# Modulation halves over three projections, roots ahead of product and shift, and two-bank logarithms and copies in a hybrid encoder layer

## The diff under test

- The twelve modulation halves move from batch 1's projection to four in each of batches 1, 2 and 3, one every fourth tile; each load is issued three iterations ahead of its use.
- `s3` goes ahead of `s1` on VectorE, and `roots` ahead of `shift` on GpSimd, with `gain` ahead of `root`.
- The 48 weight casts run in the projections of batches 1, 2 and 3.
- `logs` and `evacuate` take two PSUM banks in one instruction; the waits of `pv` follow.
- Seven instead of nine tiles' moments lie inside the attention stage.
- The loads of x and its product for the next batch, of x for the residual, and of the feed-forward weights move in their queues, and the waits ahead of the feed-forward part move to the instructions that need them.

The waits moved into `empty` and away from before it are cut.

```diff
--- before.py
+++ after.py
@@ -34,7 +34,7 @@
-MOMENTS_AT = (64, 66, 68, 70, 70, 73, 74, 74, 77)
+MOMENTS_AT = (64, 66, 68, 69, 71, 73, 74)
@@ -345,7 +345,7 @@
                 q.wait_ge(T.d_wah, 16 * (h + 1))
-                q.wait_ge(T.v_qkT, NT + h + 1)
+                q.wait_ge(T.v_qkT, NT * (h // 4 + 1) + h % 4 * 4 + 1)
                 for kk in range(8):
@@ -383,8 +383,8 @@
                     i.then_inc(T.p_in, 1)
-                    if name == "K" and NT + 2 <= g < NT + 14:
-                        ada_half(g - NT - 2)
+                    if name == "K" and g >= NT and g % 4 == 2:
+                        ada_half((g - NT) // 4)
@@ -399,8 +399,8 @@
                     q.wait_ge(T.v_ada, {1: 5}.get(g, 6) if g > 0 else 4)
-                if NT <= g <= NT + 12:
-                    q.wait_ge(T.v_adh, g - NT)
+                if g >= NT:
+                    q.wait_ge(T.v_adh, (g - NT + 3) // 4)
                 for c in range(8):
@@ -473,8 +473,8 @@
-                        q.wait_ge(T.v_ev, 4 * (un - 1) + 2 * t + hh + 1)
-                        q.wait_ge(T.a_nrm, 5 * (un - 1) + 2 * t + hh + 1)
+                        q.wait_ge(T.v_ev, 4 * (un - 1) + 2 * hh + 2)
+                        q.wait_ge(T.a_nrm, 5 * (un - 1) + 2 * hh + 2)
                     for c, (key, lo, z) in enumerate(jobs):
@@ -709,10 +709,10 @@
                 q.wait_ge(T.v_y, un)
-                for a in range(2):
-                    cs = slice(512 * a, 512 * a + 512)
-                    e.activation(out=lz[0:64, cs], in_=pp[64:128, a, :], func=AF.Ln).then_inc(T.a_nrm, 1)
-                    e.activation(out=lz[64:128, cs], in_=pp[0:64, 2 + a, :], func=AF.Ln).then_inc(T.a_nrm, 1)
+                e.activation(out=lz[0:64, :].rearrange("p (a x) -> p a x", a=2), in_=pp[64:128, 0:2, :], func=AF.Ln
+                             ).then_inc(T.a_nrm, 2)
+                e.activation(out=lz[64:128, :].rearrange("p (a x) -> p a x", a=2), in_=pp[0:64, 2:4, :], func=AF.Ln
+                             ).then_inc(T.a_nrm, 2)
...
@@ -974,10 +974,10 @@
                 q.wait_ge(T.v_y, un)
-                for a in range(2):
-                    cs = slice(512 * a, 512 * a + 512)
-                    e.tensor_copy(out=o_sb[0:64, cs], in_=pp[0:64, a, :]).then_inc(T.v_ev, 1)
-                    e.tensor_copy(out=o_sb[64:128, cs], in_=pp[64:128, 2 + a, :]).then_inc(T.v_ev, 1)
+                e.tensor_copy(out=o_sb[0:64, :].rearrange("p (a x) -> p a x", a=2), in_=pp[0:64, 0:2, :]
+                              ).then_inc(T.v_ev, 2)
+                e.tensor_copy(out=o_sb[64:128, :].rearrange("p (a x) -> p a x", a=2), in_=pp[64:128, 2:4, :]
+                              ).then_inc(T.v_ev, 2)
@@ -1041,15 +1041,16 @@
                 for it in range(NT + 2):
+                    if 0 <= it - 2 < NT:
+                        s3(b * NT + it - 2)
                     if (0 if b == 0 else 1) < it < NT:
...
                     if 0 <= it - 2 < NT:
-                        s3(b * NT + it - 2)
                         scale_k(b * NT + it - 2)
...
                         ada(it)
-                    if b == 1 and 4 <= it < 16:
-                        ada_half(it - 4)
+                    if b > 0 and it % 4 == 0 and it > 0:
+                        ada_half(4 * b + it // 4 - 5)
                     if 0 <= it - 3 < NT:
@@ -1093,12 +1094,11 @@
                     residual(b, i)
-                    if b + 1 < NB and i in (9, 12):
-                        s1((b + 1) * NT + (i - 9) // 3)
+                    if b + 1 < NB and i in (10, 13):
+                        s1((b + 1) * NT + (i - 10) // 3)
                     if b + 1 == NB and i in (3, 5):
...
-            a3_over(q, NB - 1)
             q.wait_ge(T.a_z, NB * 13)
...
@@ -1148,8 +1149,7 @@
                 q.wait_ge(T.p_adh, h)
-                if h == 0:
-                    q.wait_ge(T.a_yc, NT)
+                q.wait_ge(T.a_yc, NT * (h // 4 + 1))
                 c0 = 3 * D + 256 * h
@@ -1251,6 +1251,8 @@
                 for it in range(NT + 2):
+                    if 0 <= it - 2 < NT:
+                        roots(b * NT + it - 2)
                     if (0 if b == 0 else 2) <= it < NT:
@@ -1262,14 +1264,12 @@
                     if 0 <= it - 2 < NT:
-                        roots(b * NT + it - 2)
+                        gain(b * NT + it - 2)
                     if (0 if b == 0 else 1) <= it and it + 1 < NT:
                         root(b * NT + it + 1)
-                    if 0 <= it - 2 < NT:
-                        gain(b * NT + it - 2)
-                    if b == 1 and 3 <= it < 15:
-                        load_ada_half(it - 3)
-                    if b > 1 and it >= 2:
+                    if b > 0 and it % 4 == 1 and it < 16:
+                        load_ada_half(4 * b + it // 4 - 4)
+                    if b > 0 and it >= 2:
@@ -1279,10 +1279,6 @@
                 a1_over(q, b)
-                if b == 0:
-                    for m in range(16):
-                        q.wait_ge(T.p_pv, 4 * m + 4)
-                        precast(m)
                 group(b, 0)
@@ -1293,12 +1289,12 @@
                         group(b, 3)
-                    if b + 1 < NB and i == 9:
+                    if b + 1 < NB and i == 12:
                         root((b + 1) * NT)
-                    if b + 1 < NB and i == 11:
+                    if b + 1 < NB and i == 13:
                         root((b + 1) * NT + 1)
-                    if b + 1 < NB and i in (12, 15):
-                        shift((b + 1) * NT + (i - 12) // 3)
+                    if b + 1 < NB and i >= 14:
+                        shift((b + 1) * NT + i - 14)
                     if b + 1 == NB and i in (6, 8):
...
@@ -1500,19 +1494,19 @@
                         store_mod(it)
-                    if b == 1 and 3 <= it < 15:
-                        bias_half(it - 3)
-                    if b == 1 and 4 <= it < 16:
-                        store_mod_half(it - 4)
+                    if b > 0 and it % 4 == 2 and it < 16:
+                        bias_half(4 * b + it // 4 - 4)
+                    if b > 0 and it % 4 == 0 and it > 0:
+                        store_mod_half(4 * b + it // 4 - 5)
                     if b == 0 and 10 <= it < 14:
...
                 load_E(b, 1)
+                transpose_u(b, 0)
                 v_places_free(q, b)
                 load_V(b, 0)
-                transpose_u(b, 0)
                 q.wait_ge(T.g_qb, (b + 1) * NT)
@@ -1556,26 +1550,24 @@
                     load_w("u", 1)
-                    load_w("g", 3)
                 for i in range(NT):
                     store_x1(b * NT + i)
-                    if X2AHEAD <= i + 5 < NT:
-                        load_x2(b * NT + i + 5)
+                    if X2AHEAD <= i + 4 < NT:
+                        load_x2(b * NT + i + 4)
                     if b + 1 < NB and i in (1, 5, 9, 13):
                         load_w_in(b, (3, 4, 1, 0)[i // 4])
-                    if b + 1 == NB and i in (1, 5, 9, 13):
-                        z_done(q, b, i + 2)
-                        if i == 1:
-                            q.wait_ge(T.g_z, 3 * b + 3)
-                        load_w(("d", "g", "u", "d")[i // 4], (1, 2, 2, 2)[i // 4])
+                    if b + 1 == NB and i in (5, 9, 13):
+                        z_done(q, b, i - 2)
+                        q.wait_ge(T.g_z, 3 * b + 3)
+                        load_w(("d", "g", "u")[i // 4 - 1], (1, 2, 2)[i // 4 - 1])
                     if b + 1 < NB and i == 3:
...
                         load_x((b + 1) * NT + i // 2 - 2)
-                    if b + 1 < NB and i in (11, 13):
-                        load_x((b + 1) * NT + (i - 7) // 2)
+                    if b + 1 < NB and i in (12, 14):
+                        load_x((b + 1) * NT + (i - 8) // 2)
                     if b + 1 == NB and i == 8:
@@ -1584,11 +1576,16 @@
+            load_w("d", 2)
+            load_w("g", 3)
+            q.wait_ge(T.p_O, 2 * NB * NT)
+            for kind, g in (("u", 3), ("d", 3), ("g", 4), ("u", 4)):
+                load_w(kind, g)
             a3_over(q, NB - 1)
+            load_x1(1)
             load_gate_f(0)
-            for kind, g in (("u", 3), ("d", 3), ("g", 4), ("u", 4), ("d", 4), ("g", 5), ("u", 5), ("d", 5)):
+            for kind, g in (("d", 4), ("g", 5), ("u", 5), ("d", 5)):
                 load_w(kind, g)
-            load_x1(1)
             for blk in range(NBLK):
```

More of the change, by code:

```diff
@@ L803, in empty @@
                     q.wait_ge(T.d_o[1], 16 * blk)
+                    stored(q, NB - 1, (4, 5))
                     e.activation(out=ot[1][:, n * 512:(n + 1) * 512], in_=pp[:, 2 + n, :],
@@ L807, in act_program @@
             q.wait_ge(T.a_z, NB * 13)
-            stored(q, NB - 1, (4, 5))
             for J in range(NBLK * NFF):
@@ L1108, in empty @@
                     q.wait_ge(T.d_o[0], 16 * blk)
+                    stored(q, NB - 1, (4,))
```

## The computation

```python
mod = jax.nn.silu(c) @ w_ada[l] + b_ada[l]
shift_m, scale_m, gate_m, shift_f, scale_f, gate_f = split(mod, 6)
h = rms_norm(x, g_mix) * (1 + scale_m) + shift_m
a, g, q, k, v = split(h @ w_in, [512, 1024, 1536, 2048])
y_conv = silu(layer_norm(depthwise_conv(a * sigmoid(g)) + b_dw))
y_att = dilated_attention(rms_norm(q, g_q), rms_norm(k, g_k), v)   # 3 patterns, ALiBi, weighted by their denominators
x = x + gate_m * (concatenate([y_conv, y_att]) @ w_out)
h = rms_norm(x, g_ffn) * (1 + scale_f) + shift_f
x = x + gate_f * ((silu(h @ w_gate) * (h @ w_up)) @ w_down)
```

## Where the time went without the edit

| | |
|---|---|
| median of 3 runs | 3597.48 us (3592.63 to 3968.52) |
| the profiled execution's own time | 3593.49 us |
| its span on the slowest core | 3592.5 us |
| spans of the 8 cores | 3563.6 to 3592.5 us |
| TensorE matmul busy | 3220.0 us (90%) |
| VectorE, ScalarE, GpSimd busy | 37%, 36%, 31% |
| chain that ended last | PE 64%, DMA 9%, VectorE 9%, GpSimd 7%, issue 6% |

### Its profile

How to read it: one execution, slowest core, us unless ns; L and a number is a source line. 1 busy time by engine, 2 the same in 40 slices (tenths; PEclk the granted TensorE clock), 3 DMA queues, 4 the chain that set the end, 5 groups by cost and what they waited for, 6 DMA issues and landing times.

```text
span 3592.5 us, 67975 instructions; the slowest of 8 cores (3563.6 to 3592.5 us)
## 1 busy us (share of the span) xinstructions
PE 3220.0 (90%) x25616; PEld 2127.3 (59%) x25616; DVE 1333.3 (37%) x2184; ACT 1284.0 (36%) x2191; POOL 1122.2 (31%) x855
## 2 busy tenths in 40 slices
PE   2877876788898879988899999999999999999998
PEld 0435532345344644454577777777777777777776
DVE  1565743346654565557322222222222222222221
ACT  1336632247444754477222222222222222222221
POOL 2551454421575056705121222212121221212121
PEclk7999997899999999999999999999999999999999
DMA  9448763344845565468711112111121112211110
GB/s 178 103 120 170 171 209 79 70 100 117 265 115 125 131 215 147 103 145 256 210 54 36 54 36 75 47 45 54 36 71 36 56 40 54 71 37 54 36 54 30
DMA packets 313105, 359.73 MB, mean 100 GB/s; under 512 B 202280, under 2 KB 257176, under 8 KB 308816
## 3 DMA queue, kind: packets, MB, share of 16 engines
q1 hardware_dynamic: 286928, 317.36, 31.5%
q0 software_dynamic: 25856, 38.02, 7.3%
HBM read 270.55 MB, written 117.01 MB: 108 GB/s over the span
## 4 chain that ended last, share of the span: by engine, by line
PE 64%; DMA 9%; DVE 9%; POOL 7%; issue 6%; ACT 3%; SPq 2%; DVEq 0%; POOLq 0%; another core or an unknown queue 0%; ACTq 0%
PE pp L334 63%; POOL s_small L1181 3%; DMA s_wah<-w_ada 2%; DVE s_t L891 2%; DMA s_xt<-x 2%; ACT s_PT L704 2%; POOL s_hb L1172 1%; DMA x1s<-s_xt 1%; DMA s_wa<-w_ada 1%; DVE s_cv L995 1%; DVE s_tq L928 1%; SPq L1475 1%; DMA s_UT<-s_Us 1%; DVE s_Us L911 1%; DVE s_o_sb L980 1%
## 5 line engine op out<-in xcount | busy, mean ns | idle before, releaser
L1116 DVE TENSOR_TENSOR s_actT<-pp,s_sgB 128x256 bf16<-128x256 f32 x704 | 295.7, 424 | 1265.2 <-ACT s_sgB L813 1206.8
L334 PE MATMUL pp<-s_h2T,s_wg 128*128 128x256 bf16 x5632 | 732.5, 273 | 4.4 <-DVE s_xt L1020 4.4
L334 PE MATMUL pp<-s_h2T,s_wu 128*128 128x256 bf16 x5632 | 732.0, 273 | 0.0
L334 PE MATMUL pp<-s_wd,s_actT 128*128 128x512 bf16 x2816 | 723.2, 379 | 9.1 <-DVE s_actT L1116 9.1
L813 ACT ACTIVATE s_sgB<-pp 128x256 f32<-128x256 f32 x704 | 269.6, 383 | 1275.5 <-PE pp L334 1171.1
L334 PEld LDWEIGHTS pp<-s_h2T,s_wg 128*128 128x128 bf16 x5632 | 552.1, 98 | 219.3 <-issue 5.4
L334 PE MATMUL pp<-s_w_in_sb,s_hT 128*128 128x512 bf16 x2560 | 597.4, 391 | 54.3 <-DVE s_qkb L920 47.7
L334 PEld LDWEIGHTS pp<-s_h2T,s_wu 128*128 128x128 bf16 x5632 | 552.3, 98 | 65.0
L334 PEld LDWEIGHTS pp<-s_w_in_sb,s_hT 128*128 128x128 bf16 x2560 | 250.4, 100 | 372.0 <-issue 111.6
L334 PEld LDWEIGHTS pp<-s_wd,s_actT 128*128 128x128 bf16 x2816 | 275.5, 98 | 192.8 <-issue 10.2
L1248 POOL TENSOR_TENSOR s_hbB<-s_t1B,s_modm 128x1024 bf16<-128x1024 f32 x64 | 150.3, 2348 | 736.3 <-DVE s_t1B L1030 736.3
(11 more groups left out here) (115 smaller groups left out, 3046.0 us busy)
## 6 DMA issues: line engine op xcount, KB each, us to landing
s_xt<-x SPq DMA_DIRECT2D x128, 512.0 KB, 6.9
x1s<-s_xt SPq DMA_DIRECT2D x64, 512.0 KB, 8.3
s_x1b<-x1s SPq DMA_DIRECT2D x32, 1024.0 KB, 6.2
out<-s_ot SPq DMA_DIRECT2D x64, 512.0 KB, 3.1
vscr<-s_v_sb SPq DMA_DIRECT2D x128, 192.0 KB
s_V<-vscr SPq DMA_DIRECT2D x32, 768.0 KB, 8.5
s_w_in_sb<-wib SPq DMA_DIRECT2D x12, 1024.0 KB, 8.9
s_V<-vscr SPq DMA_DIRECT2D x48, 192.0 KB, 4.4
```

The lines of the kernel that those rows point to most:

```text
L334: return e.matmul(o, lhsT=l, rhs=r, start=st, stop=sp, skip_group_check=True)
L1116: e.tensor_tensor(out=actT[J % 5][:], in0=pp[:, 4 + J % 4, 256:512], in1=sgB[J % 2][:], op=ALU.mult).then_inc(T.v_act, 1)
```

## On the chip

Run time went up by 3.5%.

The changed kernel is slower. Against the kernel before its time is 1.0353 times as long, 95% interval 1.0323 to 1.0383: 3718.98 us in its profiled execution against 3593.49 us. Its median over all 4 runs, 3765.35 us, contains two in which one die ran at a lower clock and took longer; times and ratios in this document are of runs without that, unless a run is named with its time. The forecast was 3458 us.

What follows compares the result with a forecast made beforehand. The prediction took TensorE to be the limit in the projection stages. Its terms, -97, -30, -12 and zero for unit ends, summed to -139 us, giving 3458 us, range 3420 to 3500.

Steps and rivals of the forecast that it cites:

- with the reduction and the root ahead of product and shift they overlap, and TensorE sets the pace: Projections: new order on VectorE and GpSimd removes TensorE's idle 0.8 us a tile on some 38 of 48 tiles, -30 us.
- the halves' waits: Batch 1's projection: TensorE waits twelve times for a modulation half's weight load; loading three tiles ahead covers it, -97 us.
- attention 0: Batch 0's attention: loses its weight casts to later projections and wins back about half of its slowness, -12 us.
- the 12% that the prediction named: Batch 0's attention: the stage was said to be some 12% slow because of its weight casts.
- the half's own cost: Projections: each modulation half's own matmuls still take about 1 us, subtracted from the 109 us removed.
- Unit ends at zero: Attention unit ends: two-bank logarithms and copies save fixed cost but release the first bank later; with moved moments, zero.
- Its way to a slower kernel, 3610 us: Projections and unit ends: loads queue behind casts (78 us), 32 units wait longer (45 us), other gains lost; slower, chance 0.02.

## Afterwards

### Why the prediction was wrong

The prediction said faster, 3458 us; the kernel took 3719 us, 3.5% slower than before. The main cause is the new order of work in the projections, the sums and roots ahead of the x product and the shift. That order alone, put into the kernel before, made it 4.8% slower (ratio 1.0483, interval 1.0437 to 1.0530), and putting only the order back in the changed kernel brought it to 0.9815 of the kernel before.

- **The step that failed: "with the reduction and the root ahead of product and shift they overlap, and TensorE sets the pace", worth -30 us.** It looked at one loop, the release of K's bank, and took the shift out of it. It did not ask what shift and product would now wait for. They belong to the tile two ahead of the roots, and in the kernel before they ran without waiting for the K matmuls of the tile whose roots follow; the chain from root to root, 10.54 us in batch 2's projection, held no matmul. Behind the sums and roots they wait for those matmuls, and the transposes of the next tile, which TensorE runs ahead of the next Q and K, wait for the shift. So a closed chain, a ring, runs through TensorE, ScalarE, VectorE and GpSimd: shift, transposes, Q and K matmuls, K's square, sums, roots, and the next shift. The changed kernel's chain shows it at 14.5 to 15.8 us a tile, and TensorE waiting 198.3 us for the shift against 37.0 before. The measured price of the order is 174 us when it is added to the kernel before, and about 190 us are won when it is taken out of the changed one; the forecast was -30 us. With the root's 2.93 us power replaced by a 0.22 us multiplication (which leaves out the root of Q's and K's normalisation), and the order left as it is, the kernel took 3476 us, 243 us less than the changed one.
- **Neither engine's half of the order is the harmless one.** With GpSimd's order alone put back in the changed kernel it took about 3648 us, with VectorE's alone about 3643 us, with both about 3530 us. VectorE's new order alone makes the product wait for K's sums and lengthens the loop of K's bank to 12.5 us, 17.8 us in a tile with a half; GpSimd's new order alone closes the ring through the transposes at 13.8 us.
- **The lower clock was a consequence, and it made the loss larger.** The changed kernel's TensorE stood idle for about 3 us in each tile. In one tile of projection 2 (core 2) its granted clock fell from 1.00 to 0.50, which is 1.2 GHz, after such a pause and rose again after it had worked for some time:

```profile
core 2: us, PE busy (x) PEld busy (x) DVE busy (x) ACT busy (x) POOL busy (x), PEclk, DMA share, GB/s
1088.00:1090.00 2.00, 0.00 (x0) 0.00 (x0) 1.17 (x2) 0.00 (x0) 2.00 (x2) 1.00 0.73 237
...
1092.00:1094.00 2.00, 1.78 (x7) 0.84 (x7) 0.00 (x0) 1.02 (x1) 1.68 (x4) 0.50 0.00 1
...
1098.00:1100.00 2.00, 2.00 (x11) 0.93 (x10) 1.03 (x1) 0.60 (x1) 0.00 (x0) 1.00 1.02 197
```

The Q and K matmuls of the ring fall mostly into the slow part. A tile's 16 took 4.2 to 5.5 us; with the short root they took 3.47 us at a granted clock of 1.00. Of that kernel's 243 us, 173 us are the instruction itself (64 x 2.7); the remaining 70 us fit what the matmuls gained, though no run separates the two. The Trainium skill, "TensorE: Matmul & The Clock Gate", Part 1, says that activity releases the throttle and idling brings it back to 1.2 GHz; the tile shown agrees.
- **Halves and casts: the mechanism was right, the size was not.** Forecast were -97 us for the halves' waits and -12 us for attention 0, -109 us in all; with these parts alone the kernel measured -81 us. Projection 1 became 95 us shorter, and the halves' loads, 77.7 us of waiting before, cost nothing. Batch 0's attention went from 130 to 136 us, by core, to 124 or 125 us, so 6 to 12 us of the 12 forecast came; half of the 12% that the prediction named is 8 us over such a stage. The mis-sized term is the half's own cost, put at 1 us: TensorE also waits 24.8 us over twelve halves, 2.1 us each, until VectorE has added the bias, because the half shares bank 5 with the transposes and its sum stands behind the release of K's bank, which waits for the roots. Projections 2 and 3, which had no halves before, took 15 and 10 us more.
- **Unit ends at zero: not contradicted.** TensorE's waits for copies and logarithms grew from 11.6 us (1.9 + 1.9 for copies, 4.5 + 3.3 for logarithms) to 40.0 us (24.6 + 5.0, 9.7 + 0.7), and those for the convolution's output fell from 23.0 to 5.5 us. The kernel with everything but the order stood at 0.9815, with halves and casts alone at 0.9775. The difference, 14 us, is not clear of the noise, and it holds the moments and the moved loads as well; no run took the two-bank instructions alone, so what they are worth stays open.
- **The warning it gave was another.** Its way to a slower kernel, 3610 us, was that the halves' loads would queue behind the casts, that the casts would slow projection 1, and that the unit ends would wait longer, with the gain of the order merely lost. The waits for the loads are gone from the changed kernel, and that the order itself could cost time was not among its rivals.

### What to carry to other kernels

When an instruction is moved ahead of another on an in-order engine, the one that falls behind inherits its waits; write down, for both, which tile they belong to and what each waits for, and follow the new wait around all engines until it closes or ends. A prologue for a later tile should stand ahead of work that waits for the current tile's matmuls, because it is what lets TensorE run on. A ring's pace is the sum of its steps, however idle each engine looks: in projection 2 GpSimd's busy time fell from 42.7 to 36.1 of 60 us and TensorE's from 55.4 to 46.0, while the ring set the pace, its 2.9 us root included.

### What the hardware showed beyond that

- **A GpSimd power on 16 columns costs 2.93 us, a multiplication of the same tile 0.22 us**, both 128x16 in float32, 64 times each.
- **VectorE and GpSimd hold each other up.** The same 128x16 instruction and the x product beside it, in the changed kernel (durations in ns: min/median/max):

```profile
L1177 POOL TENSOR_SCALAR s_small<-s_small x64: 193/1022/1097, 85.1 to 1654.0; 128x16 f32<-128x16 f32 x64
...
L891 DVE SCALAR_TENSOR_TENSOR s_t<-s_xt,s_small,s_modm x64: 1274/1276/1285, 66.5 to 1626.8; 128x1024 f32<-128x1024 f32 x64
```

and in the kernel before:

```profile
L1177 POOL TENSOR_SCALAR s_small<-s_small x64: 193/203/208, 84.9 to 1524.7; 128x16 f32<-128x16 f32 x64
...
L891 DVE SCALAR_TENSOR_TENSOR s_t<-s_xt,s_small,s_modm x64: 1272/2039/2335, 66.2 to 1502.4; 128x1024 f32<-128x1024 f32 x64
```

In the changed kernel the x product (650.97 to 652.24 us in one tile) starts first, and GpSimd's instruction, started at 651.29 us, ends only at 652.31 us. Before, GpSimd's product of Q and gain (1.27 us from 1054.66 us) was under way when the x product started at 1054.97 us, and that one took 2.04 us. The Trainium skill, "SBUF — State Buffer", section "SBUF: two separate sides", says that the two engines share a port pair as an exclusive lock, and that a VectorE instruction with two SBUF inputs and a GpSimd instruction that reads SBUF block each other, the later one waiting. The x product reads two SBUF tiles (`xt`, `modm`), and in both tiles of the kernel it was the later instruction that took longer, by 0.8 us each time, as that says.

- **A granted clock of 0.81 with no idle time of TensorE on record.** In the changed kernel with both orders put back, core 2, projection 1, 560 to 600 us:

```profile
560.00:600.00 40.00, 40.00 (x194) 18.40 (x192) 20.02 (x22) 15.04 (x26) 28.32 (x25) 0.81 0.55 120
```

The 40 us on either side have 0.81 and 40.00 us of busy time as well, so pauses of TensorE are not its reason. In windows of 1 us from 560 to 600 us it is 0.81 in each, so it is not a mix of 1.2 and 2.4 GHz. This explains the length of that core's projection 1, 197 us from the first to the last matmul; cores 6 and 7 took 180 and 181 us for it in the same execution, at 0.96. The Trainium skill, "TensorE: Matmul & The Clock Gate", Part 1, tells of a peak-current limit that takes a whole die to 13/16 (0.8125) of full clock and holds it while the load lasts. The value agrees, but the extent does not: from 550 to 650 us cores 0 to 5 had 0.81, while cores 6 and 7, on one die with 4 and 5, had 1.00 and 0.97. In the feed-forward part, 2000 to 2400 us, core 2 had 1.00 with TensorE busy 400 of 400 us, so a busy TensorE alone does not bring it on. What does is not tested here.
